# A gated embedding merged into one stage over output tiles, with two constant matrices kept on chip

### Which function is being tuned?

```python
def rmsnorm(x, g):
    xf = x.astype(jnp.float32)
    y = xf * lax.rsqrt(jnp.mean(xf * xf, axis=-1, keepdims=True) + EPS)
    return (y * g.astype(jnp.float32)).astype(x.dtype)

def second_block(x, p, ...):
    ...
        m = rmsnorm(h, g_mlp[i])
        h = h + jnp.square(jax.nn.relu(m @ w_up[i])) @ w_down[i]
        gate = jax.nn.sigmoid(rmsnorm(h, g_ple[i]) @ w_ple_gate[i])   # 1024 x 1024 weights
        h = h + gate * (p[i] @ w_ple_proj[i])                         # p: 1024 tokens x 256
    return rmsnorm(h, g_final)

# the program
x = first_block(x, ...)
x = second_block(x, p_2, ...)
return third_block(x, ...)       # ends with an rmsnorm by final_norm_g_3
```

### What does the change do?

The three stages of the gated embedding become one, `gated_embedding`, which runs over the 8 output tiles: for each, the gate's 48 matmuls and then the projection's 12, with the weights of both loaded as five pieces, two tiles in flight. The embedding's rows are loaded at the start and turned by TensorE in two halves within the first gate tile, after its second and third piece. The squares of the new `hid` are now summed by GpSimd (`add_squares`), so the total over features, Ln and Exp of the next norm move from the end of this stage to the start of the next (`normalise_in_place` "n3", now with `sums`). Ones and identity are loaded once, in the first stage behind block 1 ("p1o"), into a tile that stays; the stages behind it no longer load them. Left out of the diff are further places where a loaded matrix is replaced by the kept one (`leave`, `spatial_gate`).

```diff
@@ -168,26 +168,18 @@
 
     def __init__(self, nc, part, sums, row, col=None, power=-0.5, name="scale"):
         self.nc, self.part, self.sums, self.row, self.col, self.power = nc, part, sums, row, col, power
-        names = ["ones", "ident"] if col is not None else ["ones"]
-        self.names, self.mats = names, part.sb(name + "_mats", [P, len(names), P])
-        self.n_loads = 16 * len(names)
+        self.ones, self.ident = part.dram["fixed"][:, 0, :], part.dram["fixed"][:, 1, :]
         self.total = part.ps(name + "_total", [P, C2, W2])
...
-    def load(self, sp):
-        self.part.load_matrices(sp, self.mats, self.names, self.ready)
+        self.total_done, self.logged, self.rooted, self.turned = (
+            part.sem(f"{name}_{n}") for n in ("total_done", "logged", "rooted", "turned"))
 
     def total_of_sums(self, pe):
-        pe.wait_ge(self.ready, self.n_loads)
         self.add_tile(pe, self.sums, 0, 1).then_inc(self.total_done, 1)
 
     def add_tile(self, pe, square, f, n):
-        if f == 0:
-            pe.wait_ge(self.ready, self.n_loads)
         for c in range(C2):
-            mm = self.nc.tensor.matmul(self.total[:, c, :], self.mats[:, 0, :], square[:, c * W2:(c + 1) * W2],
+            mm = self.nc.tensor.matmul(self.total[:, c, :], self.ones, square[:, c * W2:(c + 1) * W2],
                                        start=(f == 0), stop=(f == n - 1))
         return mm
...
@@ -345,10 +337,9 @@
         def _(sp):
             if gains is not None:
                 sp.dma_start(gains[:, :], norm["gain"]).then_inc(gains_in, 16)
-            if scale is not None:
-                scale.load(sp)
             if beside is not None:
-                sp.dma_start(beside[0], beside[1]).then_inc(set_aside, 16)
+                for to, what in beside:
+                    sp.dma_start(to, what).then_inc(set_aside, 16)
...
 
         @block.sync
         def _(sp):
-            if first:
-                first.load(sp)
             sp.dma_start(gains[:, :], gain).then_inc(loaded, 16)
-            again.load(sp)
...
         @block.scalar
@@ -2363,35 +2349,169 @@
                 dve.sem_inc(S["stage_used"], 1)
 
 
-def turn_rows(nc, dram, name, rows_in, n, dst):
-
-    with Part(nc, name, dram) as part:
-        ident = part.sb("ident", [P, 1, P])
-        rows = part.sb("rows", [P, NT, n])
-        cross = part.ps("cross", [P, 4, n // P, P])
-        loaded, turned, moved = (part.sem(x) for x in ("loaded", "turned", "moved"))
+def gated_embedding(nc, dram, hid, sums):
+
+    K = 2
+    with Part(nc, "ple", dram) as part:
+        m, m_hi = (part.sb(n, [P, KD, SEQ]) for n in ("m", "m_hi"))
+        pt, pt_hi = (part.sb(n, [P, K, SEQ]) for n in ("pt", "pt_hi"))
+        rows = part.sb("rows", [P, NT, K * P])
+        gate, square = (part.sb(n, [P, 2, SEQ]) for n in ("gate", "square"))
+        row = part.sb("row", [P, SEQ])[:, :]
+        gains, ident = part.sb("gains", [P, KD]), dram["fixed"][:, 1, :]
+        w, w_hi = (part.sb(n, [P, 2, KD + K, P]) for n in ("w", "w_hi"))
+        acc = [part.ps(f"acc{s}", [P, C2, W2]) for s in range(2)]
+        proj = part.ps("proj", [P, C2, W2])
+        scale = TokenScale(nc, part, sums, row)
+        PIECES = (range(0, 2), range(2, 4), range(4, 6), range(6, 8), range(8, 10))
+        w_loaded = [[part.sem(f"w_loaded{s}{j}") for j in range(5)] for s in range(2)]
+        (gains_in, rows_in, w_rounded, w_split, m_rounded, m_split, turned, moved, pt_rounded, pt_split, gate_done, proj_done, acc_free,
+         opened, proj_free, grown, squared, summed) = (part.sem(n) for n in (
+            "gains_in", "rows_in", "w_rounded", "w_split", "m_rounded", "m_split", "turned", "moved", "pt_rounded", "pt_split",
+            "gate_done", "proj_done", "acc_free", "opened", "proj_free", "grown", "squared", "summed"))
         block = part.stack.enter_context(nc.Block())
+        cut = lambda a: a.rearrange("p (c n) -> p c n", c=C2)
+        span = lambda j: slice(PIECES[j][0], PIECES[j][-1] + 1)
+        sources = (dram["w_ple_gate_2"].rearrange("(k p) c -> p k c", p=P), dram["w_ple_proj_2"].rearrange("(k p) c -> p k c", p=P))
 
         @block.sync
         def _(sp):
-            part.load_matrices(sp, ident, ["ident"], loaded)
-            sp.dma_start(rows[:, :, :], rows_in.rearrange("(t p) d -> p t d", p=P)).then_inc(loaded, 16)
+            def load(f, j):
+                if f >= 2 and j == 0:
+                    sp.wait_ge(proj_done, f - 1)
+                from_view = sources[0][:, span(j), f * P:(f + 1) * P] if j < 4 else sources[1][:, :, f * P:(f + 1) * P]
+                sp.dma_start(w[:, f % 2, span(j)], from_view).then_inc(w_loaded[f % 2][j], 16)
+            sp.dma_start(gains[:, :], dram["g_ple_2"]).then_inc(gains_in, 16)
+            for j in range(4):
+                load(0, j)
+            sp.dma_start(rows[:, :, :], dram["p_2"].rearrange("(t p) d -> p t d", p=P)).then_inc(rows_in, 16)
+            load(0, 4)
+            for f in range(1, KD):
+                for j in range(5):
+                    load(f, j)
 
         @block.tensor
         def _(pe):
-            pe.wait_ge(loaded, 32)
-            for t in range(0, NT):
-                if t >= 2:
-                    pe.wait_ge(moved, t - 1)
-                for k in range(n // P):
-                    mm = nc.tensor.transpose(cross[:, 2 * (t % 2), k, :], rows[:, t, k * P:(k + 1) * P], ident[:, 0, :])
+            M = nc.tensor.matmul
+
+            def turn(half):
+                if half:
+                    pe.wait_ge(moved, 1)
+                else:
+                    pe.wait_ge(rows_in, 16)
+                for t in range(4):
+                    for k in range(K):
+                        mm = nc.tensor.transpose(proj[:, k, t * P:(t + 1) * P], rows[:, 4 * half + t, k * P:(k + 1) * P], ident)
                 mm.then_inc(turned, 1)
+
+            def products(f, ks, out, high, low, split, first):
+                for k in ks:
+                    for c in range(C2):
+                        at = slice(c * W2, (c + 1) * W2)
+                        for i, (a, b) in enumerate(((w_hi, high), (w, high), (w_hi, low))):
+                            mm = M(out[:, c, :], rounded(a[:, f % 2, k, :]), rounded(b[:, k - first, at]),
+                                   start=(k == first and i == 0), stop=(k == first + split - 1 and i == 2))
+                return mm
+
+            scale.total_of_sums(pe)
+            for f in range(KD):
+                if f >= 2:
+                    pe.wait_ge(acc_free, f - 1)
+                for j in range(4):
+                    pe.wait_ge(w_split, 5 * f + j + 1)
+                    if f == 0:
+                        pe.wait_ge(m_split, 2 * j + 2)
+                    mm = products(f, PIECES[j], acc[f % 2], m_hi, m, KD, 0)
+                    if f == 0 and j in (1, 2):
+                        turn(j - 1)
+                mm.then_inc(gate_done, 1)
+                if f == 0:
+                    pe.wait_ge(pt_split, K)
+                else:
+                    pe.wait_ge(proj_free, f)
+                pe.wait_ge(w_split, 5 * f + 5)
+                products(f, PIECES[4], proj, pt_hi, pt, K, KD).then_inc(proj_done, 1)
+
+        @block.scalar
+        def _(act):
+            A = nc.scalar.activation
+            nc.scalar.preload_act_table_set("natural_log_exp_and_others")
+
+            def round_weights(f, j):
+                act.wait_ge(w_loaded[f % 2][j], 16 * (f // 2 + 1))
+                if f >= 2 and j == 0:
+                    act.wait_ge(proj_done, f - 1)
+                A(rounded(w_hi[:, f % 2, span(j)]), w[:, f % 2, span(j)], ACT.Copy).then_inc(w_rounded, 1)
+
+            def open_gate(f):
+                act.wait_ge(acc_free, f + 1)
+                A(gate[:, f % 2, :], gate[:, f % 2, :], ACT.Sigmoid).then_inc(opened, 1)
+
+            def square_of(f):
+                act.wait_ge(grown, f + 1)
+                if f >= 2:
+                    act.wait_ge(summed, f - 1)
+                A(square[:, f % 2, :], hid[:, f, :], ACT.Square).then_inc(squared, 1)
+
+            act.wait_ge(gains_in, 16)
+            for j in range(4):
+                round_weights(0, j)
+                for k in PIECES[j]:
+                    A(rounded(m_hi[:, k, :]), hid[:, k, :], ACT.Copy, scale=gains[:, k:k + 1]).then_inc(m_rounded, 1)
+            round_weights(0, 4)
+            scale.root(act)
+            for f in range(KD):
+                if f == 0:
+                    act.wait_ge(moved, 2)
+                    for k in range(K):
+                        A(rounded(pt_hi[:, k, :]), pt[:, k, :], ACT.Copy).then_inc(pt_rounded, 1)
+                if f + 1 < KD:
+                    for j in range(5):
+                        round_weights(f + 1, j)
+                open_gate(f)
+                if f >= 1:
+                    square_of(f - 1)
+            square_of(KD - 1)
+
+        @block.gpsimd
+        def _(pool):
```

(97 more changed lines are left out.)

2 lines of the change are left out of this document (removed).

### Where does the old version spend its time?

The page is one execution under the profiler, slowest core; times in us unless marked ns, Lnnn a source line. Parts: engine busy times, 40 slices in busy tenths (PEclk is TensorE's granted clock), DMA queues, the critical chain, the costliest instruction groups (busy, mean ns, idle before and its releaser), DMA issues. The chain is left out here.

```text
span 5155.8 us, 75322 instructions
## 1 busy us (share of the span) xinstructions
PE 4513.6 (88%) x29222; PEld 3657.3 (71%) x29222; DVE 1946.3 (38%) x2941; ACT 1552.2 (30%) x2767; POOL 443.5 (9%) x360
## 2 busy tenths in 40 slices
PE   5978887987796996978898899999979868999998
PEld 5967787965783885856633688888747656788887
DVE  3533433424223555134244343334331154433333
ACT  2442223323223333121177332122331233322221
POOL 0004400022000110002033100000100000000001
PEclk7988999988896998989999899999989979999999
DMA  2101011111210002111100111111111121111112
GB/s 81 45 18 42 2 26 55 42 49 54 77 35 32 11 7 100 49 59 37 47 17 9 33 53 46 48 49 49 46 31 37 42 61 38 46 49 49 47 47 71
DMA packets 355058, 223.53 MB, mean 43 GB/s; under 512 B 28130, under 2 KB 336002, under 8 KB 354836
## 3 DMA queue, kind: packets, MB, share of 16 engines
q1 hardware_dynamic: 354836, 220.36, 14.7%
HBM read 175.42 MB, written 24.02 MB: 39 GB/s over the span
## 5 line engine op out<-in xcount | busy, mean ns | idle before, releaser
L2495 PE MATMUL ffp_acc<-ff_m_hi_rounded,ffp_w_hi_rounded 128*128 128x512 f32 x1024 | 399.2, 390 | 0.6 <-DVE ff_m_rounded L2565 0.6
L2495 PE MATMUL ffp_acc<-ff_m_hi_rounded,ffp_w_rounded 128*128 128x512 f32 x1024 | 398.9, 390 | 0.0
L2495 PE MATMUL ffp_acc<-ff_m_rounded,ffp_w_hi_rounded 128*128 128x512 f32 x1024 | 398.9, 390 | 0.0
L2495 PE MATMUL ffp_acc<-ff_inner_hi_rounded,ffp_w_hi_rounded 128*128 128x512 f32 x1024 | 398.4, 389 | 0.0
L2495 PE MATMUL ffp_acc<-ff_inner_hi_rounded,ffp_w_rounded 128*128 128x512 f32 x1024 | 398.4, 389 | 0.0
L2495 PE MATMUL ffp_acc<-ff_inner_rounded,ffp_w_hi_rounded 128*128 128x512 f32 x1024 | 398.4, 389 | 0.0
L2506 ACT ACTIVATE ffp_w_hi_rounded<-ffp_w 128x256 fp32r<-128x256 f32 x512 | 189.5, 409 | 441.7 <-DMA ffp_w<-w_mlp_dram 219.2
L2561 DVE TENSOR_TENSOR ffp_w_rounded<-ffp_w,ffp_w_hi_rounded 128x256 fp32r<-128x256 f32 x512 | 216.6, 461 | 128.8 <-ACT ffp_w_hi_rounded L2506 123.5
L2495 PEld LDWEIGHTS ffp_acc<-ff_m_hi_rounded,ffp_w_hi_rounded 128*128 128x128 f32 x1024 | 192.7, 188 | 43.5 <-issue 3.7
L2495 PEld LDWEIGHTS ffp_acc<-ff_m_rounded,ffp_w_hi_rounded 128*128 128x128 f32 x1024 | 192.5, 188 | 40.0
L2495 PEld LDWEIGHTS ffp_acc<-ff_m_hi_rounded,ffp_w_rounded 128*128 128x128 f32 x1024 | 192.5, 188 | 40.0
(11 more groups left out here) (647 smaller groups left out, 10384.9 us busy)
## 6 DMA issues: line engine op xcount, KB each, us to landing
ffp_w<-w_mlp_dram SPq DMA_DIRECT2D x256, 128.0 KB, 2.2
ffp_w<-w_up_dram SPq DMA_DIRECT2D x128, 128.0 KB, 2.1
ffp_w<-w_down_dram SPq DMA_DIRECT2D x128, 128.0 KB, 2.2
pa_w<-w_in_dram SPq DMA_DIRECT2D x72, 128.0 KB, 2.4
pb_w<-w_in_dram SPq DMA_DIRECT2D x68, 128.0 KB, 2.4
p1o_w<-w_out_dram SPq DMA_DIRECT2D x32, 256.0 KB, 4.2
b1o_mix<-mix SPq DMA_DIRECT2D x16, 512.0 KB, 11.0
mamba_stage<-b_pool SPq DMA_DIRECT2D x9, 896.0 KB, 5.5
```

The costliest lines, as they stand in the source:

```text
L2495: mm = nc.tensor.matmul(acc[s][:, c, :], rounded(a[:, s, k, :]), rounded(b[:, k, at]), start=(k == 0 and i == 0), stop=(k == KD - 1 and i ...
```

### How long did it take before?

| quantity | value |
|---|---|
| time, median of 3 runs | 5152.52 us (5148.69 to 5153.46) |
| the profiled execution's own time | 5157.56 us |
| its span in the profile | 5155.8 us |
| PE (TensorE matmul) busy | 4513.6 us, 88% of the span |
| DVE (VectorE) busy | 1946.3 us, 38% |
| ACT (ScalarE) busy | 1552.2 us, 30% |
| POOL (GpSimd) busy | 443.5 us, 9% |
| mean granted TensorE clock | 0.925 |

### Faster or slower?

Change in run time: -0.38%.

The kernel takes 5137.44 us, the median of 10 runs (5132.01 to 5143.41); before, 5152.96 us in as many. The ratio is 0.9962 with a 95% interval of 0.9951 to 0.9974: faster by 19.6 us (13 to 25), where the two medians alone differ by 15.5 us (a ratio of 0.9970). The time lies outside the range of 5112 to 5133 us. One of the ten runs before took 7719.38 us, and the ratio, which is of fast runs alone, leaves it out; the other nine took 5147.83 to 5161.84 us. The profiled execution took 5132.01 us with a span of 5129.2 us.

What follows compares the result with a forecast made beforehand. The prediction took TensorE to bound the gate's product and hand-overs the kernel behind it; about 27 us from the stage plus about 4 us from kept matrices, 31 us in all, gave 5121 us, between 5112 and 5133 us.

Steps and rivals of the forecast that it cites:

- the gate and projection of the first tile: Start of the merged stage: done at about 3700 us, 9 us later than before, estimated from passes of 1.2 us.
- the other seven tiles: Merged loop after tile 0: seven tiles of 60 matmuls, 420 x 0.226 = 95 us, ending at 3795 us.
- the tail up to the next norm: Behind the last tile: multiply, add, square, GpSimd's sum, barrier, total, Ln and Exp, some 13 us, to 3808 us.
- the pace of the merged loop: TensorE in the merged tiles: 0.226 us a matmul, the figure given for the gate's matmuls at granted clock 1.00.
- the two matrices kept on chip: First norm of block 2, last stage and some others: less waiting and issue, about 4 us gained after load cost.
- merged loop that keeps TensorE fed: Tiles 1 to 7 of the merged stage: 420 matmuls at 0.226 us each, 95 us in all.
- The other outcome that it priced: Merged loop starves TensorE: one projection bank and late weight loads cost 35 us in all, giving 5156 us; slower: 0.03.
- the late embedding inside the first tile: Tile 0: VectorE's copies of turned halves, then the embedding's rounding and split, follow activation splits ending at 3687.9 us.
- the old projection loop: Projection before the change: 38.5 us for 96 matmuls worth 21.7 us, so its matmuls do not set its pace.

### Why was the prediction wrong: the sum was too large, and one engine was misread?

**The step that failed.** The forecast took 27.6 us off the stage of the gated embedding, and 21.8 us came. Its three terms were all too small: the gate and projection of the first tile, done 28.8 us after the stage's start instead of 27.8 us; the other seven tiles, 98.6 us instead of 95 us; the tail up to the next norm, 14.2 us instead of 13 us. These 1.0 + 3.6 + 1.2 = 5.8 us are the whole miss in the stage, and the pace of the merged loop is the largest of them. A further 4 us were counted for the two matrices kept on chip, and the kernel's time does not show them. The forecast was a gain of 31 us; against 19.6 us by the ratio or 15.5 us by the medians some 2 to 6 us more are missing, and their cause stays open.

**The main cause of the gain.** The stage became 21.8 us shorter (163.4 to 141.6 us), and the kernel 19.6 us faster by the ratio, with an interval of 13 to 25 us. Two things were taken away. First, the stage that turned the embedding, with a barrier on either side: a gap of 20.3 us in which TensorE worked 4.2 us. Second, the sums of squares on TensorE: the projection took 36.4 us for 96 products worth 21.7 us, mostly because four summing passes, some 1.77 us, stood behind each tile from the second on, six times in all (10.6 us). Another 2.6 us, by an estimate of 0.2 us for each of 13 matmuls, was half clock behind the gap. With the sums put back on TensorE inside the merged loop the stage took 153.0 us instead of 141.6 us, and the kernel's time was that of before (ratio 1.0001, 0.9992 to 1.0010); of these 11.4 us some 4.7 us are a table load and waits for the squares that came with the sums, and this kernel was spared some 1.6 us of half clock. Moved to GpSimd without the merge, the sums gave nothing (164.8 us): VectorE's add beside GpSimd's sum takes 3.0 us instead of 1.2 us and sets the pace instead, and the tail grows by 5.8 us. With the sums on GpSimd, one stage with all gate tiles ahead of all projections took 151.7 us, and running each projection behind its gate tile brought that to 141.6 us: the merged tile of 14 us, in which VectorE works some 6.3 us, hides the slow add, and TensorE does not wait in it. With the two matrices kept on chip and nothing merged the old three stages were already 4.3 us shorter (159.1 us), at least 1.7 us of it by a better granted clock; so the merge and the sums account for 17 to 22 us of stage, and one profile each does not say it closer.

**The balance.** Won: 20.3 us for the turning stage and 36.4 - 21.7 = 14.7 us in the projection. Given back: the first gate tile ends 4.1 us later (22.8 us after the stage's start instead of 18.7 us); its projection takes 6.0 us instead of 2.7 us (a wait of 2.0 us, then half clock), 3.3 us; the last seven tiles take 98.6 us where 76.1 us of gate and 19.0 us of projection at the old pace would be 95.1 us, 3.5 us; the tail takes 14.2 us instead of 11.9 us, 2.3 us. 35.0 - 4.1 - 3.3 - 3.5 - 2.3 = 21.8 us. The 4.1 us of the first gate tile are a first product 0.6 us later, nine more matmuls at half clock (some 1.8 us) and the two turnings of the embedding inside the tile (0.79 us each).

**Right: direction and structure.** The forecast of a merged loop that keeps TensorE fed held: no wait in tiles 1 to 7. The other outcome that it priced, loads and one projection bank costing 5 us a tile, did not come. The tail (14.2 us against 13 us forecast) and the first tile (28.8 against 27.8 us) were close; the late embedding inside the first tile was seen as a cost.

**Wrong: the pace of the merged loop.** It was taken from the old gate loop, 0.2265 us a matmul. Measured were 0.2333 us on most and 98.6 us in all instead of 95 us. With the 32-byte gains tile allocated behind the weights, and nothing else changed, the same tiles took 95.2 us at 0.2267 us a matmul: the start of the weights in memory was the reason for some 2.8 us, half clock on the first few matmuls for most of the rest, and no step of the forecast looked at either.

**Wrong: the kept matrices.** The forecast counted 4 us for the ones and the identity kept on chip. The waits are gone where it said (2.2 us in the last stage, 1.7 us in the first norm of block 2), but with the kept matrices alone the kernel's time was unchanged: 1.0000, 0.9989 to 1.0010. A gain of 4 us is within that interval, but not shown.

**Wrong in its reason: the old projection loop.** The forecast said of the projection, 38.5 us for matmuls worth 21.7 us, that its matmuls are not what sets its pace. That came from counting only the 96 products. The same row of the profile showed 124 matmuls and TensorE busy for 37.26 of 38.50 us: a loop at TensorE's limit. So the saving in the projection came out about right by luck; the same working would have promised it to a merged loop that kept the sums on TensorE, and that loop was 11.4 us longer.

**What stays open.** In most of the timed kernels the total gained less than the stage's length would give: with the sums back on TensorE the stage is 10.4 us shorter than before and the kernel no faster. A good part of what the profiles differ by lies outside the change: the last stage ahead of everything that was changed has its first matmul at 1978.5 us in the profile before and at 1970.7 us in the one after, and anywhere from 1970.7 to 1988.7 us in the eight profiles, all with the same code up to there. Behind the stage the kernel before has the shortest way of all (1320.2 us to the end, 1321.0 to 1326.3 us in the others), so its single profile may be a fortunate one there; no run settles it.

### What carries over to other kernels?

Before calling a loop bound by waits, compare TensorE's busy time with its window and count all its matmuls, not only the products: the small summing passes were 1.77 of 4.49 us a tile here. Work moved to GpSimd is free only where VectorE has slack, as VectorE's add of two SBUF operands took 2.7 to 3.2 us beside GpSimd's sum instead of 1.2 us; merge into a longer tile first, then move. And judge a change of a few microseconds by the length of its stage in the traces, not by the total, which here scatters by more, and read the granted clock beside it: the same four summing matmuls took 1.98 us at granted clock 1.00 and 3.68 us at 0.54.

### What did the runs show of the hardware?

VectorE beside GpSimd, from the timelines of the changed kernel (VectorE, then GpSimd):

```profile
3748.51 1.22 DVE L2512 TENSOR_TENSOR ple_gate<-ple_gate,ple_proj 128x1024 f32<-128x1024 f32 x1 [1.64 <-PE ple_proj L2412]
3749.77 2.71 DVE L2514 TENSOR_TENSOR all_hid<-all_hid,ple_gate 128x1024 f32<-128x1024 f32 x1
```

```profile
3748.99 2.41 POOL L164 TENSOR_TENSOR all_sums<-all_sums,ple_square 128x1024 f32<-128x1024 f32 x1 [11.60 <-ACT ple_square L2454]
```

The multiply, with one operand in PSUM, took its usual 1.22 us while GpSimd ran. The add, with both operands in SBUF, started inside GpSimd's sum and ended at 3752.48 us, 1.08 us after it (3751.40 us): it got nearly all of its work done only once GpSimd was through. The add ended 1.08 us behind GpSimd's sum in the kernel with all gate tiles ahead of all projections as well, and 1.09 us behind it in the old three stages with only the sums moved to GpSimd. The Trainium skill, "SBUF — State Buffer", section "Who interferes with whom", says that a VectorE instruction with two SBUF inputs contends with a GpSimd instruction that reads SBUF, and that the order of issue decides which of the two is blocked; the trace agrees, with 2.71 us beside the sum and 1.22 us without it.

TensorE's pace changed with the place where the weights start: 0.2333 us a matmul of 512 columns with the weight tiles 32 bytes off a multiple of 64, 0.2267 us with them on it, both at granted clock 1.00. Why 32 bytes matter no run shows.

A wait of about 2 us in TensorE around the end of the first tile was followed by half clock (0.43 us a matmul) in three kernels: the changed one (2.00 us), the one with all gate tiles ahead of all projections in one stage, and the one with the first tile's projection moved into the second tile (2.33 us each). It was followed by no fall in two others: the one with the gains behind the weights (2.07 us) and the one with the sums back on TensorE (2.00 us). So the cost of such a wait varies from profile to profile, here from 2.0 us to some 4 us with the matmuls at half clock.
